# Twelve of the 31 taps of a depthwise convolution moved from VectorE to ScalarE and GpSimd, with one modulation row block moved behind the layer norm

**Profile.** How to read it: one execution, slowest core, us unless ns; L and a number is a source line. 1 busy time by engine, 2 the same in 40 slices (tenths; PEclk the granted TensorE clock), 3 DMA queues, 4 the chain that set the end, 5 groups by cost and what they waited for, 6 DMA issues and landing times.

```text
span 3384.8 us, 64254 instructions
## 1 busy us (share of the span) xinstructions
PE 3227.3 (95%) x23962; PEld 2692.3 (80%) x23962; DVE 2163.1 (64%) x4303; ACT 1042.5 (31%) x1529; POOL 348.9 (10%) x162
## 2 busy tenths in 40 slices
PE   9898898899999999999999878999999999999998
PEld 2674876799998888888878434999998888887886
DVE  0555364597767677677853693696766776767843
ACT  0332231334223333333333203433223333332233
POOL 0430000456000000000000000564000000000000
PEclk9897999899999999999999899999999999999999
DMA  8342010334333343433333132334333334333332
GB/s 306 127 143 100 4 52 21 102 119 125 109 103 119 117 123 113 124 114 115 106 112 124 54 118 84 106 119 125 106 107 117 123 113 124 114 122 106 108 121 68
DMA packets 103837, 373.17 MB, mean 110 GB/s; under 512 B 12320, under 2 KB 14368, under 8 KB 103456
## 3 DMA queue, kind: packets, MB, share of 16 engines
q1 hardware_dynamic: 103712, 371.40, 34.9%
HBM read 369.52 MB, written 1.84 MB: 110 GB/s over the span
## 4 chain that ended last, share of the span: by engine, by line
PE 88%; DVE 7%; issue 2%; ACT 1%; DMA 1%; POOL 0%; DVEq 0%; ACTq 0%; SPq 0%
PE bank L1173 36%; PE bank L1255 32%; PE bank L1121 4%; PE bank L934 3%; PE bank L963 3%; PE bank L1232 2%; PE bank L916 2%; DVE arena L1777 2%; PE bank L1247 1%; DMA ring<-in_w_tiles 1%; PE bank L907 1%; PE bank L1183 1%; PE bank L944 0%; DVE gated L1362 0%; PE bank L1150 0%
## 5 line engine op out<-in xcount | busy, mean ns | idle before, releaser
L1173 PE MATMUL bank<-h_parts,split 128*128 128x384 f32 x6912 | 1274.5, 340 | 21.8 <-POOL h_parts L581 19.8
L1173 PEld LDWEIGHTS bank<-h_parts,split 128*128 128x128 f32 x6912 | 1202.5, 189 | 29.5 <-issue 17.3
L1255 PE MATMUL bank<-split,coef_parts 128*128 128x512 f32 x4608 | 1102.2, 395 | 10.3 <-DVE coef_parts L1704 10.2
L1255 PEld LDWEIGHTS bank<-split,coef_parts 128*128 128x128 f32 x4608 | 852.9, 188 | 183.6 <-DVE coef_parts L1704 10.7
L629 ACT ACTIVATE split<-ring 128x1024 fp32r<-128x1024 f32 x544 | 575.8, 1059 | 1364.2 <-PE bank L1255 692.9
L1697 DVE TENSOR_TENSOR split<-ring,split 128x1024 fp32r<-128x1024 f32 x440 | 536.2, 1219 | 139.6 <-ACT split L629 139.3
L574 POOL TENSOR_TENSOR split<-ring,split 128x1024 fp32r<-128x1024 f32 x104 | 263.0, 2532 | 789.7 <-ACT split L629 789.7
L1704 DVE TENSOR_TENSOR coef_parts<-gated,coef_parts 128x384 fp32r<-128x384 f32 x256 | 141.9, 555 | 279.4 <-ACT coef_parts L807 279.1
L1674 DVE TENSOR_TENSOR hot_i<-iota_h,routes_t 128x1536 f16<-128x1536 f16 x256 | 243.3, 950 | 10.3 <-ACT gated L782 10.3
L934 PE MATMUL bank<-ring,silc 128*2 128x512 f32 x384 | 174.9, 613 | 17.4 <-DMA ring<-in_w_tiles 10.0
L1745 DVE SCALAR_TENSOR_TENSOR gated<-bank,gated 128x384 f32 (+1 forms) x128 | 71.3, 557 | 142.3 <-PE bank L1232 142.3
(11 more groups left out here) (238 smaller groups left out, 2437.1 us busy)
## 6 DMA issues: line engine op xcount, KB each, us to landing
ring<-in_e_u SPq DMA_DIRECT2D x256, 512.0 KB, 3.6
ring<-in_e_v SPq DMA_DIRECT2D x256, 512.0 KB, 3.5
ring<-in_w_tiles SPq DMA_DIRECT2D x183, 512.0 KB, 4.2
x_sb<-in_x_t SPq DMA_DIRECT2D x2, 768.0 KB, 7.1
y_t<-gated SPq DMA_DIRECT2D x4, 384.0 KB, 2.6
smallm<-in_mixer SPq DMA_DIRECT2D x1, 1375.5 KB, 9.7
smallm<-in_mixer SPq DMA_DIRECT2D x1, 1375.0 KB, 7.9
small<-in_small SPq DMA_DIRECT2D x1, 736.0 KB, 4.1
```

The source lines that it names most:

```text
L1173: mm = pe.matmul(out, part(e, x, c * P, (c + 1) * P), hp4[:, y, c, :], start=(c == 0 and x == 0 and y == 0), stop=(c == DC - 1 and x == 1))
L1255: mm = pe.matmul(bank[2 * b + hf][:, :], cp4[:, sl, x, b * P:(b + 1) * P], part(e, y, hf * 512, (hf + 1) * 512), start=False, stop=True, s ...
```

**Old kernel.**

- median of 3 runs: 3388.42 us (3386.99 to 3388.73)
- the profiled execution's own time: 3386.99 us
- its span in the profile: 3384.8 us
- mean granted TensorE clock: 0.975 of full speed
- busy: TensorE / VectorE / ScalarE / GpSimd: 95% / 64% / 31% / 10%
- GLU product of the first chunk starts: 1900.99 us
- GLU products of the fifth, sixth and eighth chunk start (17.07 us a chunk): 1969.29, 1986.36, 2020.50 us
- the last two chunks are joined: 2037.58 to 2038.59 us
- variance products / first product of pw2 start: 2042.22 / 2058.49 us

**Reference program.**

```python
def _conformer_conv(h, i, p, seg_len):
    n, T, D = h.shape
    z = h @ p['w_pw1'][i] + p['b_pw1'][i]
    z = z[..., :D] * jax.nn.sigmoid(z[..., D:])
    segs = T // seg_len
    zr = z.reshape(n * segs, seg_len, D)
    zr = lax.conv_general_dilated(zr, p['conv_k'][i][:, None, :].astype(zr.dtype), window_strides=(1,),
                                  padding=((CONV_HALF, CONV_HALF),), dimension_numbers=('NWC', 'WIO', 'NWC'),
                                  feature_group_count=D) + p['conv_b'][i]
    z = _layernorm(zr.reshape(n, T, D), p['lnc_g'][i], p['lnc_b'][i])
    return jax.nn.silu(z) @ p['w_pw2'][i] + p['b_pw2'][i]
```

**Change tried.** VectorE adds taps 0 to 18 only. ScalarE makes the products of taps 19 to 30 (`prod`, two buffers of twelve), GpSimd adds the twelve up in four steps into `acq`, and VectorE adds `acq` in the join of the chunk. Besides, the block `mod_rows(11)` of TensorE and its evacuation by ScalarE are moved from the end of the taps to a place behind the variance products and ahead of pw2; TensorE waits for all eight SiLU chunks before `mod_turn(11)`.

```diff
-TAP_ROUND = 4
+DVE_TAPS = 19
+POOL_TAPS = CONV_W - DVE_TAPS
+TAP_STEP, TAP_ROUND = 4, 4
...
+        prod = ar(CO + 9216 + 7 * T, 2 * POOL_TAPS * T).rearrange("p (s w t) -> p s w t", s=2, t=T)
...
             pool.memset(zc[:, :, :, :], 0.0).then_inc(pool_init, 1)
+            for m in range(DC):
+
+                pool.wait_ge(prod_ready, POOL_TAPS * (m + 1))
+                pr = prod[:, m % 2]
+                q = POOL_TAPS // 4
+                pool.tensor_tensor(pr[:, 0:2 * q], pr[:, 0:2 * q], pr[:, 2 * q:4 * q], ALU.add).then_inc(pool_tap, 1)
+                pool.wait_ge(pool_tap, 4 * m + 1)
+                pool.tensor_tensor(pr[:, 0:q], pr[:, 0:q], pr[:, q:2 * q], ALU.add).then_inc(pool_tap, 1)
+                pool.wait_ge(pool_tap, 4 * m + 2)
+                pool.tensor_tensor(pr[:, 0], pr[:, 0], pr[:, 1], ALU.add).then_inc(pool_tap, 1)
+                pool.wait_ge(pool_tap, 4 * m + 3)
+                pool.tensor_tensor(acq[:, m, :], pr[:, 0], pr[:, 2], ALU.add).then_inc(pool_tap, 1)
             rests(1)
...
                 act.wait_ge(halo_done, 2 * m + 2)
+                if m >= 2:
+                    act.wait_ge(pool_tap, 4 * m - 4)
+                with act.Fori(0, POOL_TAPS // TAP_STEP) as it:
+                    for t in range(TAP_STEP):
+                        w = DVE_TAPS + t
+                        act.activation(prod[:, m % 2, bass.ds(it * TAP_STEP + t, 1), :].rearrange(
+                                           "p o (r t) -> p (o r) t", t=ROW),
+                                       zc[:, m, :, bass.ds(it * TAP_STEP + w, ROW)], ACT.Copy,
+                                       scale=small[:, bass.ds(it * (DC * TAP_STEP) + (SM["conv_k"][0] + DC * w + m),
+                                                              1)]).then_inc(prod_ready, 1)
             mod_evac(10)
-            mod_evac(11)
...
                                bias=sm("lnc_b", c, c + 1)).then_inc(conv_act, 1)
+            mod_evac(11)
             for m in range(8):
...
             mod_rows(10)
-            pe.wait_ge(glu_done, 8)
-            mod_rows(11)
             for c in range(DC - 3, DC):
...
             mod_turn(10)
+            mod_rows(11)
+            pe.wait_ge(conv_act, 8)
             mod_turn(11)
             for m in range(8):
                 if m >= 4:
                     pe.wait_ge(pw2_ev, m - 3)
-                linear(POS["pw2"] + m, bank[m % 4][:, 0:T], hs, conv_act if m == 0 else None)
+                linear(POS["pw2"] + m, bank[m % 4][:, 0:T], hs)
...
                 out = row((acc, accs)[t % 2], m)
-                dve.wait_ge(conv_tap, val(i, TAP_ROUND, m * CONV_W + t - 1))
+                dve.wait_ge(conv_tap, val(i, TAP_ROUND, m * DVE_TAPS + t - 1))
...
             def conv_join(m):
 
-                dve.wait_ge(conv_tap, CONV_W * (m + 1))
-                dve.tensor_tensor(acc[:, m, :], acc[:, m, :], accs[:, m, :], ALU.add).then_inc(conv_done, 1)
+                dve.wait_ge(pool_tap, 4 * (m + 1))
+                dve.wait_ge(conv_tap, DVE_TAPS * (m + 1))
+                st.link(dve.tensor_tensor(acc[:, m, :], acc[:, m, :], accs[:, m, :], ALU.add))
+                dve.tensor_tensor(acc[:, m, :], acc[:, m, :], acq[:, m, :], ALU.add).then_inc(conv_done, 1)
...
-                with dve.Fori(0, (CONV_W - 3) // TAP_ROUND) as it:
+                with dve.Fori(0, (DVE_TAPS - 3) // TAP_ROUND) as it:
                     for t in range(TAP_ROUND):
                         conv(m, it, 3 + t)
```

More of the change, by code:

```diff
@@ L343, in build_trunk @@
         conv_tap = sem("conv_taps_added")
+        prod_ready = sem("conv_products_ready")
+        pool_tap = sem("conv_products_added")
         conv_done = sem("conv_chunks_done")
```

**Effect.** New time over old: 1.0079, so slower.

| | time, median | range |
|---|---|---|
| before, measured beside it | 3388.57 us | 3386.99 to 3389.31 |
| after | 3414.53 us | 3412.8 to 3417.5 |

The ratio is 1.0079, with a 95% interval of 1.006 to 1.0096: the change makes the kernel 26 us slower. The profiled execution after has a span of 3411.9 us, 27.1 us longer than the one before.

What follows compares the result with a forecast made beforehand. VectorE was taken to bound the convolution, its taps stopping for GpSimd's additions. +21 us in the convolution and +9 for moving `mod_rows(11)` gave +30 us: predicted 3417 us, range 3370 to 3438.

Steps and rivals of the forecast that it cites:

- 21 us more in the convolution: Convolution: a chunk costs 11.3 + 8.9 = 20.2 us, so the statistics move from 2038.6 to about 2060 us.
- The first step: Convolution before: VectorE sets the pace at 17.07 us a chunk; TensorE needs 11.28 us and waits.
- VectorE's own work: Convolution: 12 taps fewer (-6.4 us) and one addition more (+0.6) leave VectorE about 11.3 us a chunk.
- GpSimd needs 9.9 us a chunk: Convolution: GpSimd's additions of 2304, 1152, 384 and 384 columns take 5.2 + 2.7 + 1.0 + 1.0 us.
- ScalarE's products are hidden: Convolution: ScalarE makes 12 products, estimated at 6.5 us a chunk, in idle time.
- GpSimd's additions cost VectorE about 8.9 us a chunk: Convolution: taps read two SBUF operands and stop for each GpSimd addition, losing some 8.9 us a chunk.
- one place of the kernel before: Four GpSimd additions there: VectorE's additions of two SBUF operands took up to 1.38 us, otherwise 0.546.
- How the loss is spread: Convolution: each chunk costs 20.2 us; the eighth starts near 2040 us, its last join about 19 us later.
- The move of `mod_rows(11)` costs 9 us: Between variance products and pw2: pw2 starts about 20 us after the variance products instead of 11, +9 us.
- What the sum left out: The sum was +30 us: +21 in the convolution and +9 for the move of `mod_rows(11)`.
- The strongest way to the other side: Convolution: fused taps do not meet GpSimd, VectorE and TensorE run at about 11.5 us a chunk; 3359 us.

**Why the prediction was right, and which step of it missed.**

The forecast was 3417 us: 21 us more in the convolution and 9 us for the moved block. The measured time is 3414.5 us, 26 us more than before.

The main cause of the 26 us is that VectorE's taps and join additions, which read two SBUF operands, and GpSimd's additions, which read SBUF as well, exclude each other. The offloaded work ran for the most part not beside VectorE but in its place. Taking 12 of 31 taps away saved VectorE 5.8 us a chunk (17.07 to 11.30 in a chunk without disturbance), and GpSimd's additions took 8.4 us a chunk back: a pair of chunks takes 39.36 us (11.30 + 28.06), which is 16.8 us over twice 11.30. Of these 16.8 us, 8.7 fell on 17 fused taps, 6.7 on two join additions and 1.4 on taps 0 and 1, which are TENSOR_SCALAR instructions with one SBUF operand. Over eight chunks the convolution became 20.3 us longer; the moved block and what follows it added the rest.

With the two accumulators moved to PSUM, so that a fused tap reads one SBUF operand and taps 0 and 1 write to PSUM, and all else of the change kept, the kernel took 3365.9 us instead of 3414.5 and was faster than before. With the same GpSimd additions put on scratch data beside the original 31 taps, it took 3462.0 us instead of 3388.7. With GpSimd's additions replaced by memsets of about the same length, which only write (this kernel leaves 12 of the 31 taps out of its result), it took 3372.9 us.

Point by point:

- The first step was that VectorE sets the pace of the convolution. Right: before, a chunk took 17.07 us of VectorE and TensorE waited for each join, 24.3 us in six waits. After, TensorE waits 54.0 us for the joins in seven waits.
- VectorE's own work falls to about 11.3 us a chunk. Right: the undisturbed chunks take 11.30 us.
- GpSimd needs 9.9 us a chunk. The addition of 2304 columns took 5.05 to 5.08 us where nothing stood in its way, the others 2.6, 1.0 and 1.0 to 1.2: right.
- ScalarE's products are hidden. Right: 12 in 6.22 us a chunk, each 0.604 us long and overlapping the next, and ScalarE was idle besides.
- GpSimd's additions cost VectorE about 8.9 us a chunk. Measured 8.4 us in the changed kernel, and 8.6 us beside the original taps: right in size. It was read from one place of the kernel before, where VectorE lost about 0.76 us beside each GpSimd addition of 1.0 us. The forecast did not say how 8.9 follows. It comes out if each of the four additions lets VectorE work for 0.24 us, whatever its length (9.9 less 0.96); 0.76 of 9.9 us would have been 7.5. It held for the fused taps too. But that place also shows what the prediction left out, that a TENSOR_SCALAR from SBUF to SBUF is held (0.33 us alone, 1.02 beside the additions):

```profile
622.94 0.33 DVE L1366 TENSOR_SCALAR gated<-gated,scale,modv 128x128 f32<-128x128 f32 x1
...
625.91 1.02 DVE L1366 TENSOR_SCALAR gated<-gated,scale,modv 128x128 f32<-128x128 f32 x1
```

- How the loss is spread was wrong. I had a chunk cost 20.2 us evenly, the eighth starting near 2040 us and its join ending 19 us later. In fact an undisturbed chunk of 11.3 us and one of 28.1 alternate; the eighth started at 2028.70 and its join ended 30.2 us later, at 2058.89. The two misses cancel, since the sum of both engines' work is the same (2060 had been forecast). I had expected the taps to stop for each addition. They do so in the second chunk of a pair; in the first, the running chain of taps keeps GpSimd out until it breaks. Part of the fit to 2060 is rounding: eight chunks of 20.2 us from 1901 us end near 2063, and the measured mean was 19.7.
- The move of `mod_rows(11)` costs 9 us. Too high: from the variance products to pw2 it is 18.7 us instead of 10.8, +7.9. The block took 13.89 us; the 14.6 us of the forecast was the time of `mod_rows(10)`, and `mod_rows(11)` had taken 14.3 us under the taps (2021.17 to 2035.50). The `mod_turn(11)` behind it took 1.91 us and not 3.54. As pw2 gains from the busy TensorE ahead of it, the net cost is smaller still: with the block put back alone the kernel took 3408.8 us, 5.7 us less, though the ranges of the two kernels overlap (3407.8 to 3414.4 against 3412.8 to 3417.5).
- What the sum left out: 1.4 us more from the last join to the end of the variance products, and 1.8 us less in pw2. The variance products take 7.35 us instead of 5.43: the granted clock was 0.50, the lower level, in their first 3.7 us, after TensorE had stood for 19.9 us, where it had been 1.00 before. pw2 starts at 1.00 instead of 0.50. The forecast of +30 us stood at +29.6 when pw2 started (20.3 + 1.4 + 7.9, where the sum had 21 + 9), and 2.5 us of it came back by the end: 26 us measured, 3414.5 against 3417 forecast. (3388.4 + 30 is 3418; the forecast was rounded down.) That the total came within 3 us is in part luck, as errors of 1 to 3 us with both signs cancel in it.
- The strongest way to the other side, a time of 3359 us if the fused taps do not meet GpSimd, is what the kernel with PSUM accumulators nearly shows: 3365.9 us. Its joins still meet GpSimd, which that figure had left out.

The Trainium skill, page "SBUF — State Buffer", section "Who interferes with whom", says that a VectorE instruction with two SBUF inputs contends with a GpSimd instruction that reads SBUF, not with one that only writes it, and that one with at most one SBUF input outside the two-port modes does not contend. By that rule, the runs agree in all three parts: the taps were held up by GpSimd's additions (17.75 us for 17 taps), not by memsets in their place (9.07 us), and not by the additions once their accumulators lay in PSUM (7.96 us for 15 taps).

**What to carry to other kernels.**

Before work is moved from VectorE to GpSimd, count the SBUF operands on both sides. Here VectorE's instructions read two and GpSimd's read SBUF, so nearly the sum of their times counted, not the longer one, and 5.8 us saved a chunk at the price of 8.4 was a loss. A trace of the kernel before may hold one place where the two meet, as this one did; look for lines whose longest duration is far above the median. Where PSUM banks are free, an accumulator there takes the second SBUF operand away. Before a block is moved out of a stretch in which its engine would be idle, compare what covers it in the new place: here 13.9 us of TensorE that had run under the taps found only partial cover behind the variance products. It made that stretch 7.9 us longer, of which pw2 gave some back by its faster start.

**What the runs showed of the hardware.**

- A chain of VectorE instructions with two SBUF operands keeps GpSimd out for longer than one instruction. A tap is 0.61 us long and the next starts 0.53 us after it, so they overlap; GpSimd's addition issued among them was 8.66 us long instead of 5.15 and ended 5.0 us after an instruction with one SBUF operand had followed the taps. Once GpSimd's additions ran it was the other way round: VectorE's next two additions took 4.90 and 2.87 us instead of 0.55, each ending just behind one of GpSimd's.
- A TENSOR_SCALAR in f32 from SBUF to SBUF (0.48 us alone) was held up even by a memset of GpSimd, to 4.07 us; the same instruction with its output in PSUM took 0.668 to 0.680 us in all eight chunks, in seven of which an addition of GpSimd was running. The line of that instruction in the kernel with PSUM accumulators (ns min/median/max):

```profile
L1830 DVE TENSOR_SCALAR bank<-arena,small x8: 668/669/680, 1905.2 to 1997.6; 128x384 f32<-128x384 f32 x8
```

- PSUM accumulators cost the taps almost nothing: a tap took 604 to 623 ns (median 611) with them, and 599 to 620 ns (median 605) with accumulators in SBUF when GpSimd only wrote memsets.
